# Scores moved in front of the attention sums, transposes two steps later, pooling's running sum behind the softmax scaling, in a hybrid attention block

### Which function is being tuned?

```python
z = rms_norm(h, norm_gain)
q, k, v, g_attn, u_pool, g_pool = split(z @ w_in)       # widths 1024,128,128,1024,1024,1024
q, k = partial_rotary(q, pos), partial_rotary(k, pos)
# chunks of 64 queries see the own and the previous chunk and the 16 meta tokens
m = maximum(max(s), sink); p = exp(s - m)
p = p / (sum(p) + exp(sink - m)); o_attn = p @ v
# trailing means over 2, 4, 8, 16 tokens on four channel groups
o_pool = ((window_sum(u) / count - u) @ w_pool[g]) * pool_scale
gated = concat(silu(g_attn) * o_attn, silu(g_pool) * o_pool)
h = h + gated @ w_out
y = rms_norm(h, final_norm_gain)[:, 16:]
```

### What was edited?

On TensorE the projection's second tile runs 5 of its 8 steps before the transposes instead of 3. The next chunk's scores come after the remaining 3 steps, directly in front of the attention sums, and no longer between transposes and steps. The sums over the window keys wait for the two copies of transposed probabilities (`pt_hi`); only the last matmul, over the meta keys, waits for `pt_lo`. On VectorE the scaling of the probabilities comes ahead of the running sum, pooling and halo copies.

```diff
-SOFTMAX_STEPS = 3
+SOFTMAX_STEPS = 5
@@ VectorE, attend_group
                 def attend_group(g, last):
                     for sub in range(4):
                         n = NCH * h + 4 * g + sub
+                        for half in range(2):
+                            heads = slice(4 * half, 4 * half + 4)
+                            dve.wait_ge(s_exp, 2 * n + half + 1)
+                            ve.tensor_tensor(dsum[:, heads], den[:, heads], esink[:, heads], ALU.add).then_inc(d_sum, 1)
+                            dve.wait_ge(d_sum, 2 * n + half + 1)
+                            ve.reciprocal(rden[:, heads], dsum[:, heads]).then_inc(d_rcp, 1)
+                            dve.wait_ge(d_rcp, 2 * n + half + 1)
...
+                            ve.tensor_tensor(pr, pr, rden[:, heads].unsqueeze(2).to_broadcast([P, 4, 2 * CH]), ALU.mult).then_inc(p_ready, 1)
+
                         if sub in (1, 2):
...
                             ve.tensor_copy(ubuf[:, PRE - META:PRE], halo[:, 2 * g + sub, :]).then_inc(u_halo, 1)
-                        for half in range(2):
...
-                            ve.tensor_tensor(pr, pr, rden[:, heads].unsqueeze(2).to_broadcast([P, 4, 2 * CH]), ALU.mult).then_inc(p_ready, 1)
-
@@ TensorE, attend_group
                         transposes(0).then_inc(t_done, 1)
+                        project(slot, 1, SOFTMAX_STEPS, KT)
+
 
                         if not (last_group and sub == 3):
                             scores(n + 1, 4 * g + sub + 1)
-                        project(slot, 1, SOFTMAX_STEPS, KT)
-
-                        pe.wait_ge(pt_lo, n + 1)
+                        pe.wait_ge(pt_hi, 4 * n + 2)
                         pe.wait_ge(vw_in, n + 1)
                         ob = ps[:, OB, :]
 
                         for kv in range(2):
                             te.matmul(ps[kv * HD:kv * HD + HD, OB, :], vw[:, kv, :], pt[:, kv, :], start=True, stop=False)
+                        pe.wait_ge(pt_lo, n + 1)
                         te.matmul(ob, vmeta[0:96, :], ptm[0:96, :], start=False, stop=True).then_inc(o_done, 1)
```

More of the change, by code:

```diff
@@ L936, in attend_group @@
                         n = NCH * h + 4 * g + sub
+                        for half in range(2):
[5 more added lines that the diff above has]
+                            dve.wait_ge(d_rcp, 2 * n + half + 1)
+                            pr, at_meta = probs[:, :, half * KPITCH:half * KPITCH + 2 * CH], META0 + META * half
+                            ve.tensor_tensor(pmeta[:, :, half, :], probs[:, :, at_meta:at_meta + META],
+                                             rden[:, heads].unsqueeze(2).to_broadcast([P, 4, META]), ALU.mult)
+                            ve.tensor_tensor(pr, pr, rden[:, heads].unsqueeze(2).to_broadcast([P, 4, 2 * CH]), ALU.mult).then_inc(p_ready, 1)
                         if sub in (1, 2):
```

### What did one profiled run look like?

The page is one execution under the profiler, slowest core; times in us unless marked ns, Lnnn a source line. Parts: engine busy times, 40 slices in busy tenths (PEclk is TensorE's granted clock), DMA queues, the critical chain, the costliest instruction groups (busy, mean ns, idle before and its releaser), DMA issues.

```text
span 1261.3 us, 16835 instructions
## 1 busy us (share of the span) xinstructions
PE 1239.1 (98%) x6085; PEld 999.5 (79%) x6085; DVE 779.0 (62%) x1237; ACT 568.9 (45%) x1346; POOL 177.0 (14%) x178
## 2 busy tenths in 40 slices
PE   9999999899999999999999999999999999999996
PEld 9788888777777777888788888887777777788885
DVE  6553635457575756957776544436666676695757
ACT  6632222255454545433656322224555555434435
POOL 1154645500000001100011211111000000200000
PEclk9999999999999999999999999999999999999998
DMA  9525344401001111833252211111111011252333
GB/s 355 201 84 176 124 153 137 143 34 35 34 34 34 34 34 62 339 100 117 90 193 72 98 50 50 50 50 34 34 48 37 34 34 35 87 208 91 117 100 150
DMA packets 34137, 122.60 MB, mean 97 GB/s; under 512 B 3552, under 2 KB 3584, under 8 KB 34080
## 3 DMA queue, kind: packets, MB, share of 16 engines
q1 hardware_dynamic: 21392, 74.98, 17.5%
q0 software_dynamic: 12688, 46.83, 10.4%
HBM read 100.83 MB, written 20.97 MB: 97 GB/s over the span
## 4 chain that ended last, share of the span: by engine, by line
PE 92%; DVE 3%; ACT 2%; issue 1%; POOL 1%; DMA 1%; ACTq 0%; POOLq 0%; DVEq 0%
PE ps L1098 19%; PE ps L1099 19%; PE ps L1100 19%; PE ps L1339 7%; PE ps L1341 7%; PE ps L1340 7%; PE ps L1257 3%; PE ps L1312 3%; PE ps L1290 2%; PE ps L1313 1%; PE ps L1140 1%; PE ps L1109 1%; PE ps L1164 1%; PE ps L1147 1%; PE ps L1165 1%
## 5 line engine op out<-in xcount | busy, mean ns | idle before, releaser
L1098 PE MATMUL ps<-zh,wsplit 128*128 128x512 f32 x1072 | 422.9, 394 | 0.1
L1099 PE MATMUL ps<-zl,wsplit 128*128 128x512 f32 x1072 | 418.7, 391 | 0.0
L1100 PE MATMUL ps<-zh,wsplit 128*128 128x512 f32 x1072 | 418.3, 390 | 0.0
L762 DVE TENSOR_TENSOR wsplit<-wraw,wsplit 128x1024 fp32r<-128x1024 f32 x124 | 186.6, 1505 | 117.0 <-ACT wsplit L495 116.9
L1098 PEld LDWEIGHTS ps<-zh,wsplit 128*128 128x128 f32 x1072 | 201.6, 188 | 45.1 <-DVE wsplit L762 0.6
L1100 PEld LDWEIGHTS ps<-zh,wsplit 128*128 128x128 f32 x1072 | 201.6, 188 | 42.7
L1099 PEld LDWEIGHTS ps<-zl,wsplit 128*128 128x128 f32 x1072 | 201.7, 188 | 40.8
L495 ACT ACTIVATE wsplit<-wraw 128x1024 fp32r<-128x1024 f32 x124 | 132.4, 1068 | 157.9 <-PE ps L1341 149.0
L1339 PE MATMUL ps<-wsplit,gsh 128*128 128x512 f32 x448 | 174.7, 390 | 2.2 <-DVE gsl L1008 2.2
L1340 PE MATMUL ps<-wsplit,gsh 128*128 128x512 f32 x448 | 174.3, 389 | 0.0
L1341 PE MATMUL ps<-wsplit,gsl 128*128 128x512 f32 x440 | 171.2, 389 | 0.0
(11 more groups left out here) (158 smaller groups left out, 1415.1 us busy)
## 6 DMA issues: line engine op xcount, KB each, us to landing
wraw<-in_wa SPq DMA_DIRECT2D x36, 512.0 KB, 3.5
wraw<-wt SPq DMA_DIRECT2D x32, 512.0 KB, 3.2
wraw<-in_wq SPq DMA_DIRECT2D x24, 512.0 KB, 3.5
tq<-in_wq POOLq DMA_DIRECT2D x8, 1024.0 KB, 6.2
wt<-tq POOLq DMA_DIRECT2D x8, 1024.0 KB, 5.1
wraw<-wc SPq DMA_DIRECT2D x16, 512.0 KB, 3.2
wraw<-in_wb SPq DMA_DIRECT2D x16, 512.0 KB, 3.3
rows<-in_x POOLq DMA_DIRECT2D x16, 512.0 KB, 10.6
```

What stands on the lines that cost most here:

```text
L762: ve.tensor_tensor(wl[:, slot, 0:size], wraw[:, slot, 0:size], wh[:, slot, 0:size].bitcast(F32), ALU.subtract).then_inc(w_lo, 1)
L1098: te.matmul(ps[:, PB[bank], :], w_h, rhs_z(zh, tb, k), start=k == 0, stop=False)
L1099: te.matmul(ps[:, PB[bank], :], w_h, rhs_z(zl, tb, k), start=False, stop=False)
L1100: last = te.matmul(ps[:, PB[bank], :], w_l, rhs_z(zh, tb, k), start=False, stop=k == KT - 1)
```

### What were the times without the change?

| what | value |
|---|---|
| time, median of 3 runs | 1264.59 us (1264.45 to 1267.05) |
| profiled execution: its own time, its span | 1263.11 us, 1261.3 us |
| TensorE busy, share of the span | 1239.1 us, 98% |
| VectorE busy | 779.0 us, 62% |
| ScalarE busy | 568.9 us, 45% |
| granted TensorE clock, mean | 0.995 of full speed |
| chain of work that ended last | TensorE 92%, VectorE 3%, ScalarE 2% |
| TensorE idle before the output projection (L1339), for VectorE L1008 | 2.2 us in 3 waits |
| TensorE idle before the attention sums (L1312), for VectorE L983 | 1.2 us in 2 waits |
| one tanh of a projection bank on ScalarE (L641), 64 of them | 599 ns |

### What was predicted before the run?

The prediction took TensorE to bound the attention stage. Waits of 6.5 us in third chunks, 0.1 per second chunk of the second half and 0.4 per half's last chunk were summed as +7 us: 1271.5 us, range 1265.5 to 1276.

### Did it help?

Slower: a run takes 0.66% more time than it did.

The kernel with the change took 1273.72 us (median of 6 runs, 1270.98 to 1275.17) against 1264.74 us before (median of 6 runs, 1263.93 to 1267.05). The ratio is 1.0066, with a 95% interval of 1.0053 to 1.0079: slower by 9.0 us. The profiled execution of after took 1270.98 us, with a span of 1269.2 us; that of before had a span of 1261.3 us.

A forecast was written before the change was run, and what follows sets the result against it.

The forecast's parts named there:

- The bank wait: Third chunk of each group: TensorE's transpose waits for the projection bank, 0.8 us in 8 chunks, 6.5 us.
- the same 1.36 us: Two projection steps per chunk move transposes, and the exponentials that follow from them, back by 1.36 us.
- The second chunks: Second chunks of the groups in the second half: claimed to lose perhaps 0.1 us each.
- The last chunks: Last chunk of each half, having no scores before its sums: claimed to lose some 0.4 us.
- earlier sums win back little: Attention sums on TensorE: starting earlier gains little, since the correction still waits for the subtraction; no size given.
- its strongest way to the other side: Scores before sums hide two slow first projections (0.50 against 0.39 us) per chunk: 7 us back, time stays 1264.5 us.

### Why was the prediction right, and where its sizes were off?

**Main cause.** The loss comes from putting pooling's running sum behind the softmax scaling. In the third chunk of each group tanh may not write its buffer before the running sum there has been used, the gate product needs tanh, and TensorE's transpose of the meta probabilities goes into the bank that the gate product frees. With the sum behind the scaling, that series begins only when the exponentials are done: TensorE waited in all eight third chunks, 9.0 us of idle time, and such a chunk took 15.9 us instead of 14.74. The place of that sum cost 14.8 us in all. With only the third chunks' running sum put back ahead of the scaling, the kernel took 1262.0 us instead of 1273.72, and the eight waits were gone. With the change in VectorE's order made alone it took 1274.92 us, with the change in TensorE's order alone 1258.95, against 1265.23 before.

**The bank wait.** The prediction named this series, its eight places and its links. It added the same 1.36 us, for the two projection steps that TensorE now runs earlier, to the end of the exponentials and to the time of the transpose, so that in its sum those steps neither cause nor heal the wait. Both were right: the wait is there without the later transposes, and with them it is gone when the sum is ahead. Its size was short: 0.8 us a chunk was forecast, and the meta transpose was 1.34 us late (of which the profile shows 1.17 as idle time). About 0.26 us of the difference lies along the series, mostly in hand-overs from engine to engine: from the end of the last exponential to the end of the gate product it took 6.48 us (958.32 to 964.80), where the prediction added up 6.22. About 0.22 lies in TensorE coming back earlier: from the last transposes of one chunk to the place of the next meta transpose it was 14.63 us before (943.40 to 958.03), and would have been 14.41 after (949.10 to 963.51), because the new order is shorter, and the prediction left the chunk at its old length.

**The second chunks.** The prediction allowed 0.1 us, without a working, in those of the second half. They took 15.2 us against 14.5 for an undisturbed chunk, 0.7 us each. Here the copy of the halo (the last tokens of the first half, kept for the pooling windows) stands behind the running sum, ScalarE's copy into the pooling buffer waits for it, and that copy frees the bank. The series is shorter than that of the third chunk by the gate product only. The second chunks of the first half had no term at all; they lost 0.2 us each, 16.4 us against 16.21 with TensorE's order alone.

**The last chunks.** Some 0.4 us at the end of each half was forecast, where no scores stand between the transposes and the sums; these chunks took 14.38 us against 14.05, 0.33.

**The step that failed** is the one that gave TensorE's new order no saving: "earlier sums win back little". That was true of the wait that was split, so that only the sums' last matmul waits for VectorE's subtraction (`pt_lo`). It was not true of the order of the matmuls. Moving the scores away from the transposes saves about 0.2 us in each chunk, and TensorE's order alone made the kernel 6.3 us faster, 1258.95 against 1265.23 us. The prediction had such a saving as its strongest way to the other side, at 7 us, and took it from the first projection behind the scores, whereas the rows put it on the step from transposes to scores: 0.53 us there, 0.36 us from transposes to a projection. The long first projection that it went by, 0.50 us in place of 0.39, did not go away: it follows the transposes now, with 0.48 us.

**Why the sum still came out.** In part by luck: the waits were underestimated by about as much as the saving that was left out. (The losses that the prediction lists, 6.5, 0.4 and 0.8 us, add up to 7.7; it wrote 7 and gave the rest no working.) In place of a loss of 7 us there were a loss of 14.8 us from the running sum's place (the whole change against TensorE's order alone) and a gain of 6.3 us from that order. The measured 9.0 us are about the difference of these two, and the 7 us forecast were half of the first, with none of the second. The direction and the cause were forecast for the right reason; that the size came near was not.

The Trainium skill, in TensorEngine Tiling (Array Packing), Key Properties, says that changing the tiling mode drains TensorE. The rows agree in direction: the profile marks transposes and projections 128*128, the scores 64*128 and the window sums 128*64, and the step from transposes to scores takes 0.17 us more than that from transposes to a projection. The old order goes between such shapes one time more per chunk. That the drain is the reason was not tried by a run of its own.

### What carries over to other kernels?

When work on an engine that is far from busy is moved behind other work, follow what it frees: here 3.6 us of VectorE work, at 62% busy, held a buffer, the buffer a tanh, the tanh a bank, and the bank the engine that had no time to spare. Compute the slack at the last link against the length that the bottleneck's round will have after the change: with a round shorter by 0.2 us the same series cost a third chunk 1.35 us in place of 1.2. And where a change has two parts, price each alone: here the order of the matmuls gains 6.3 us, and with three steps before the transposes instead of five 8.1 us (1257.16 against 1265.23), all of which the other part more than took back.

### What did the runs show that was not expected?

A small matmul's neighbour has a price that its own duration doesn't show. The score matmuls cost the same 1.18 us up to the next instruction whether a projection or the attention sums followed, but they started 0.53 us after the last four transposes, where a projection started after 0.36 us; 0.17 us in each of the 30 chunks that run scores is 5.1 us, most of the 6.3.

Runs of one kernel differ by 0.3%, and the mean granted clock goes with it, close under its upper level of 2.4 GHz: of the kernel before, the fastest of 15 runs took 1261.92 us at a mean granted clock of 0.998 of full speed, the slowest 1266.2 us at 0.993. Single profiled executions can therefore differ by 2 to 4 us without any change; the distances between chunks within a trace, which agree to 0.05 us, are the better measure.
